# A hybrid decoder layer on eight cores: out-projection by tile, a new order around it, and a search step on two columns

## The diff under test

The out-projection does all four weight blocks for the first tile and then all four for the second, and the last down-projection block counts its first tile as done on its own. ScalarE's epilogues wait for the tile that they read. GO and the norm of O go by tile, and the list that orders O, A, S, GO and O2 is written out anew. At the end of a sequence, 14 of the 16 up-projection blocks stand ahead of AT. The X stage has 12 steps instead of 10, with its norm in three parts. The reciprocal of the first tile's softmax sums is taken at the next tile's first score block. The search does its count and threshold steps for both tiles at once.

```diff
+D_TAIL = 1
+B_UP = 14
     def s_mix(po, pa, p, pf):
-        o, a, t, s = cut("O", po, 5), cut("A", pa, 13), cut("O2", po, 2), cut("S", p, 6)
-        go, gf = cut("GO", po, 1), cut("GF", pf, 1)
-        return (s[0:1] + a[0:1] + s[1:3] + a[1:2] + s[3:4] + gf + o[0:4] + a[2:4] + go + a[4:5] + s[4:5]
-                + a[5:10] + s[5:6] + a[10:12] + o[4:5] + a[12:13] + t[0:2])
...
+    MIX = ("s0 s1 a0 a1 s2 g0 s3 o0 o1 o2 o3 a2 m0 a3 a4 m1 s4 a5 o4 a6 a7 a8 o5 a9 a10 s5 t0 a11 t1 a12")
...
         if first(p) or p >= NP:
-            order += weave(s_AT(p - 1), weave(up, s_X(p - 1, 0, 10)) + weave(dn[0:8], s_X(p - 1, 10, 19))
-                           + cut("AN", p, 2) + dn[8:16])
-            order += s_X(p - 1, 19, 20) + cut("F", p - 2, 1)
+            order += weave(up[0:B_UP], s_X(p - 1, 0, 12))
+            order += weave(s_AT(p - 1), up[B_UP:] + weave(dn[0:8], s_X(p - 1, 12, 23)) + cut("AN", p, 2) + dn[8:16 - D_TAIL])
+            order += dn[16 - D_TAIL:] + s_X(p - 1, 23, 24) + cut("F", p - 2, 1)
...
     # TensorE, stage_O
-            for a in range(2):
-                if cg == 0:
-                    pe.wait_ge(*b_free[2 * a + nh])
-                for c4 in range(4):
-                    mm = e.matmul(out=bb(2 * a + nh), lhsT=mixT[:, 4 * cg + c4, a * 128:(a + 1) * 128],
-                                  rhs=w[:, c4, :], start=(cg == 0 and c4 == 0), stop=(cg == 1 and c4 == 3))
-                b_free[2 * a + nh] = (a_mixss, 2 * p + a + 1)
-            mm.then_inc(p_mix, 1)
+            for a in range(2):
+                for k in range(4):
+                    cg, nh = k // 2, k % 2
+                    w = (weights() if a == 0 else ring[(n0 + k) % N_RING]).rearrange("p (a b) -> p a b", a=4)
...
+                    if a == 1:
+                        mm.then_inc(p_mix, 1)
+                if a == 0:
+                    mm.then_inc(p_mix0, 1)
     # TensorE, stage_D: the same for the last 16 - D_TAIL .. 15 blocks, with p_dn0 after the first tile
...
     # ScalarE, stage_O and stage_F
-                act.wait_ge(p_mix, 4 * (p + 1))
+                act.wait_ge(p_mix0, p + 1)
                 for a in range(2):
+                    if a == 1:
+                        act.wait_ge(p_mix, 4 * (p + 1))
                     e.activation(out=mo[:, a, :], in_=bb(2 * a, 2), func=AF.Copy).then_inc(a_tmpm, 1)
...
     # VectorE, stage_T
+                    dve.wait_ge(v_th, t)
                     for a in range(2):
                         n = (i0 + a + 1) * 128
-                        dve.wait_ge(v_th, 2 * t - 1 + a)
                         e.tensor_scalar(out=junk8[:, a, 0:n], in0=S2[:, a, 0:n], scalar1=thr[:, a:a + 1], scalar2=None,
                                         op0=ALU.is_ge, op1=ALU.add, accum_out=cnt[:, a:a + 1]).then_inc(v_cnt, 1)
-                    for a in range(2):
-                        dve.wait_ge(v_cnt, 2 * t + a + 1)
-                        e.tensor_scalar(out=uw[:, a:a + 1], in0=cnt[:, a:a + 1], scalar1=float(topk) - 0.5,
-                                        scalar2=wtab[:, a, k:k + 1], op0=ALU.is_ge, op1=ALU.mult).then_inc(v_uw, 1)
-                    dve.wait_ge(v_thp, q + 1)
-                    for a in range(2):
-                        dve.wait_ge(v_uw, 2 * t + a + 1)
-                        e.tensor_scalar(out=thr[:, a:a + 1], in0=uw[:, a:a + 1], scalar1=nhalf[:, a, k:k + 1],
-                                        scalar2=thr[:, a:a + 1], op0=ALU.add, op1=ALU.add).then_inc(v_th, 1)
+                        if a == 0:
+                            dve.wait_ge(v_thp, q + 1)
+                            e.tensor_tensor(out=thm, in0=thr, in1=nhalf[:, :, k], op=ALU.add).then_inc(v_thm, 1)
+                    dve.wait_ge(v_cnt, 2 * t + 2)
+                    e.scalar_tensor_tensor(out=uw, in0=cnt, scalar=float(topk) - 0.5, in1=wtab[:, :, k],
+                                           op0=ALU.is_ge, op1=ALU.mult).then_inc(v_uw, 1)
+                    dve.wait_ge(v_uw, t + 1)
+                    dve.wait_ge(v_thm, t + 1)
+                    e.tensor_tensor(out=thr, in0=uw, in1=thm, op=ALU.add).then_inc(v_th, 1)
```

More of the change, by code:

```diff
@@ L254, in build @@
     thr, cnt, uw, tha, thf = sm(2), sm(2), sm(2), sm(2), sm(2)
-    misc = sm(8)
+    thm = sm(2)
     ring = [take(BF16, [128, 2048]) for _ in range(N_RING)]
@@ L422, in build @@
     p_v, a_v, p_z, a_z = sem("p_v"), sem("a_v"), sem("p_z"), sem("a_z")
-    v_thi = sem("v_thi")
+    v_thi, v_thm = sem("v_thi"), sem("v_thm")
     p_idx, a_relu, v_S, v_max, v_T, v_w, v_cnt, v_uw, v_th, v_thp, v_tf, v_negm = (
@@ L444, in build @@
     a_fss, a_r3, a_tmpf, o_gf, o_out = sem("a_fss"), sem("a_r3"), sem("a_tmpf"), sem("o_gf"), sem("o_out")
+    p_mix0, p_dn0 = sem("p_mix0"), sem("p_dn0")
     a_sm, a_sf, d_negs = sem("a_sm"), sem("a_sf"), sem("d_negs")
@@ L470, in s_mix @@
     def s_mix(po, pa, p, pf):
-        o, a, t, s = cut("O", po, 5), cut("A", pa, 13), cut("O2", po, 2), cut("S", p, 6)
-        go, gf = cut("GO", po, 1), cut("GF", pf, 1)
-        return (s[0:1] + a[0:1] + s[1:3] + a[1:2] + s[3:4] + gf + o[0:4] + a[2:4] + go + a[4:5] + s[4:5]
-                + a[5:10] + s[5:6] + a[10:12] + o[4:5] + a[12:13] + t[0:2])
+        out = []
+        for t in MIX.split():
+            k = int(t[1:])
+            st, q = {"s": ("S", p), "a": ("A", pa), "o": ("O", po), "t": ("O2", po), "m": ("GO", po), "g": ("GF", pf)}[t[0]]
+            out += [(st, q, k)] if 0 <= q < NP else []
+        return out
+    MIX = ("s0 s1 a0 a1 s2 g0 s3 o0 o1 o2 o3 a2 m0 a3 a4 m1 s4 a5 o4 a6 a7 a8 o5 a9 a10 s5 t0 a11 t1 a12")
     def s_X(p, lo, hi):
-        return cut("X", p, 20)[lo:hi]
+        return cut("X", p, 24)[lo:hi]
     order = []
@@ L491, in build @@
         else:
[L492 to L495, removed]
+            order += weave(weave(s_I(p), up), s_X(p - 1, 0, 12))
+            both = weave(s_AT(p - 1), dn[0:16 - D_TAIL])
+            h = len(both) * 10 // 20
+            rest = weave(both[0:h], s_X(p - 1, 12, 23))
             rest += weave(both[h:], cut("AN", pa, 2) + cut("SN", p, 1))
-            rest += s_X(p - 1, 19, 20) + cut("F", p - 2, 1)
+            rest += dn[16 - D_TAIL:] + s_X(p - 1, 23, 24) + cut("F", p - 2, 1)
             rest += s_mix(p - 1, pa, p, p - 2)
@@ L539, in build @@
     i0, i1, i2, i3, i4 = (at("WS", 0, 0) + 1, at("A", 1, 9), at("I", 1, 0), at("O", 0, 3), at("D", 0, 4))
-    ig = at("GO", 0, 0) + 1
+    ig = at("GO", 0, 1) + 1
     mid = prep_items(N_PREP0, N_PREP1)
@@ L822, in stage_X @@
         def stage_X(p, k):
-            a, u, k = k // 10, 2 * p + k // 10, k % 10
+            a, u, k = k // 12, 2 * p + k // 12, k % 12
             lo, hi = ((2, 3), (1, 3))[a]
@@ L866, in stage_X @@
                 b_free[hi] = (a_Hn, u + 1)
-            elif k == 9:
+            elif k == 11:
                 pe.wait_ge(a_gn, 2 * (u + 1))
@@ L882, in stage_O @@
         def stage_O(p, k):
-            if k == 4:
+            if k > 0:
                 return
-            cg, nh = k // 2, k % 2
-            w = weights().rearrange("p (a b) -> p a b", a=4)
+            n0 = taken[0]
             pe.wait_ge(o_mixA, 2 * (p + 1))
@@ L889, in stage_O @@
             for a in range(2):
-                if cg == 0:
-                    pe.wait_ge(*b_free[2 * a + nh])
-                for c4 in range(4):
-                    mm = e.matmul(out=bb(2 * a + nh), lhsT=mixT[:, 4 * cg + c4, a * 128:(a + 1) * 128],
-                                  rhs=w[:, c4, :], start=(cg == 0 and c4 == 0), stop=(cg == 1 and c4 == 3))
-                b_free[2 * a + nh] = (a_mixss, 2 * p + a + 1)
-            mm.then_inc(p_mix, 1)
+                for k in range(4):
+                    cg, nh = k // 2, k % 2
+                    w = (weights() if a == 0 else ring[(n0 + k) % N_RING]).rearrange("p (a b) -> p a b", a=4)
+                    if cg == 0:
+                        pe.wait_ge(*b_free[2 * a + nh])
+                    for c4 in range(4):
+                        mm = e.matmul(out=bb(2 * a + nh), lhsT=mixT[:, 4 * cg + c4, a * 128:(a + 1) * 128],
+                                      rhs=w[:, c4, :], start=(cg == 0 and c4 == 0), stop=(cg == 1 and c4 == 3))
+                    if a == 1:
+                        mm.then_inc(p_mix, 1)
+                if a == 0:
+                    mm.then_inc(p_mix0, 1)
+                for nh in range(2):
+                    b_free[2 * a + nh] = (a_mixss, 2 * p + a + 1)
         def stage_O2(p, a):
@@ L920, in stage_D @@
         def stage_D(p, k):
-            fg, nh = k % 8, k // 8
-            w = weights().rearrange("p (a b) -> p a b", a=4)
-            pe.wait_ge(o_aT, 16 * p + 2 * fg + 2)
+            if k > 16 - D_TAIL:
+                return
+            ks = range(k, 16) if k == 16 - D_TAIL else (k,)
+            n0 = taken[0]
             for a in range(2):
[L925 to L931, removed]
+                for k in ks:
+                    fg, nh = k % 8, k // 8
```

(66 more changed lines are left out.)

## The program it belongs to

```python
u = rms_norm(h, norm_pre_mix[i]); proj = u @ w_in[i]
q, k, v, qi, ki, wi, z, xbc, dt = jnp.split(proj, offsets, axis=-1)
# indexer: score = sum_h w[t,h] * relu(qi[t,h] . ki[s]), causal;
# each query keeps its top 256 keys; softmax attention over them with a T5 bias
attn = sparse_attention(q, k, v, qi, layer_norm(ki, ...), wi, rel_bias)
ssd = ssd_mixer(z, xbc, dt, ...)          # Mamba-2, chunks of 128 tokens
mix = jnp.concatenate([attn, ssd], axis=-1) @ w_out[i]
h = h + rms_norm(mix, norm_post_mix[i])
f = rms_norm(h, norm_pre_mlp[i]) @ w_mlp_up[i]
f = jnp.square(jax.nn.relu(f)) @ w_mlp_down[i]
h = h + rms_norm(f, norm_post_mlp[i])
```

## Baseline

| what | value |
|---|---|
| time, median of 3 (lowest to highest) | 2723.9 us (2719.79 to 2724.79) |
| profiled execution, its own time | 2731.59 us |
| its span, slowest core (core 1) | 2730.0 us |
| spans of all cores | 2710.8 to 2730.0 us |
| mean granted TensorE clock, core 1 | 0.891 |
| TensorE busy | 2100.6 us (77%) |
| VectorE busy | 1691.8 us (62%) |
| ScalarE busy | 1566.9 us (57%) |
| GpSimd busy | 1173.4 us (43%) |

### One profiled run, no edit

How to read it: one execution, slowest core, us unless ns; L and a number is a source line. 1 busy time by engine, 2 the same in 40 slices (tenths; PEclk the granted TensorE clock), 3 DMA queues, 4 the chain that set the end, 5 groups by cost and what they waited for, 6 DMA issues and landing times.

```text
span 2730.0 us, 47909 instructions; the slowest of 8 cores (2710.8 to 2730.0 us)
## 1 busy us (share of the span) xinstructions
PE 2100.6 (77%) x14616; PEld 1270.2 (47%) x14616; DVE 1691.8 (62%) x3541; ACT 1566.9 (57%) x2651; POOL 1173.4 (43%) x1072
## 2 busy tenths in 40 slices
PE   3625668989888878846879798989888888882967
PEld 2404526464555536324356464646463635531535
DVE  2166274867879798992004448494959889798000
ACT  4425437576766657553565556566675756653652
POOL 0173635445463615333235463636352543513533
PEclk9758889989999989977989898989899989995979
DMA  9888976655555637423457565656474644632446
GB/s 278 260 273 257 307 234 220 211 191 192 201 186 194 205 109 230 139 93 116 160 187 230 200 218 195 214 192 215 163 233 140 208 153 159 200 101 77 157 153 223
DMA packets 154108, 523.62 MB, mean 192 GB/s; under 512 B 16513, under 2 KB 32001, under 8 KB 151170
## 3 DMA queue, kind: packets, MB, share of 16 engines
q1 hardware_dynamic: 139154, 452.40, 50.4%
q0 software_dynamic: 13552, 56.63, 6.7%
q10 hardware_dynamic: 1152, 11.53, 1.3%
HBM read 468.92 MB, written 42.99 MB: 188 GB/s over the span
## 4 chain that ended last, share of the span: by engine, by line
PE 50%; issue 16%; ACT 14%; DMA 8%; POOL 6%; DVE 3%; SPq 2%; ACTq 0%; POOLq 0%; DVEq 0%
PE be L915 13%; PE be L928 11%; PE be L637 6%; PE be L893 4%; PE al L765 3%; DMA arena<-w_down 3%; PE al L739 2%; SPq L1696 2%; DMA arena<-x 2%; ACT arena L1083 2%; PE al L744 2%; PE al L789 1%; DMA E_d<-arena 1%; POOL arena L1588 1%; ACT arena L1199 1%
## 5 line engine op out<-in xcount | busy, mean ns | idle before, releaser
L1391 DVE TENSOR_SCALAR_CACHE_REDUCE arena<-arena 128x384 int8<-128x384 f32 (+6 forms) x728 | 1048.0, 1477 | 1.5 <-DVE arena L1400 1.5
L1357 DVE SCALAR_TENSOR_TENSOR arena<-al,arena 128x512 f32<-128x512 f32 (+3 forms) x320 | 213.8, 670 | 591.7 <-ACT al L1073 572.0
L915 PE MATMUL be<-arena 128*128 128x256 bf16 x4096 | 523.3, 288 | 10.5 <-ACT arena L1222 9.0
L928 PE MATMUL be<-arena 128*128 128x512 bf16 x2048 | 498.0, 391 | 7.2 <-DMA arena<-wblk 6.4
L1083 ACT ACTIVATE arena<-al 128x1024 bf16<-128x1024 f32 x272 | 278.0, 1022 | 355.8 <-PE al L744 252.7
L915 PEld LDWEIGHTS be<-arena 128*128 128x128 bf16 x4096 | 411.5, 103 | 105.6 <-issue 34.8
L1622 POOL TENSOR_TENSOR arena<-arena 128x512 bf16<-128x512 f32 x256 | 267.1, 1047 | 350.2 <-ACT arena L1222 348.5
L928 PEld LDWEIGHTS be<-arena 128*128 128x128 bf16 x2048 | 203.9, 101 | 262.5 <-issue 43.6
L637 PE MATMUL be<-arena 128*128 128x256 bf16 x2048 | 249.8, 284 | 65.9 <-ACT be L1187 33.6
L1222 ACT ACTIVATE arena<-be 128x512 f32<-128x512 f32 x256 | 152.5, 596 | 248.7 <-PE be L915 235.2
L637 PEld LDWEIGHTS be<-arena 128*128 128x128 bf16 x2048 | 206.4, 102 | 110.7 <-issue 76.2
(11 more groups left out here) (191 smaller groups left out, 3217.5 us busy)
## 6 DMA issues: line engine op xcount, KB each, us to landing
arena<-wblk SPq DMA_DIRECT2D x730, 512.0 KB, 4.7
arena<-x SPq DMA_DIRECT2D x64, 512.0 KB, 5.9
arena<-w_up POOLq DMA_DIRECT2D x16, 1024.0 KB, 12.7
out<-arena SPq DMA_DIRECT2D x32, 512.0 KB, 6.6
wblk<-arena POOLq DMA_DIRECT2D x29, 512.0 KB, 8.9
arena<-w_in ACTq DMA_DIRECT2D x8, 1408.0 KB, 17.9
arena<-w_down POOLq DMA_DIRECT2D x16, 512.0 KB, 10.8
arena<-w_down POOLq DMA_DIRECT2D x8, 1024.0 KB, 11.7
```

Of the source, the lines that this page charges most:

```text
L915: mm = e.matmul(out=bb(k % 2)[:, f * 256:(f + 1) * 256], lhsT=wv[:, kc, f * 128:(f + 1) * 128], rhs=hnT[:, kc, :], start=(kc == 0), stop=( ...
L928: mm = e.matmul(out=bb(2 * a + nh), lhsT=aT[:, 4 * fg + f4, a * 128:(a + 1) * 128], rhs=w[:, f4, :], start=(fg == 0 and f4 == 0), stop=(fg ...
L1357: e.scalar_tensor_tensor(out=Sc, in0=ab(2 * (n % 2) + half)[:, 0:wd], scalar=wI[p % 2][:, a, h:h + 1], in1=pert[:, c:c + wd] if h == 0 els ...
L1391: e.tensor_scalar(out=junk8[:, a, 0:n], in0=S2[:, a, 0:n], scalar1=thr[:, a:a + 1], scalar2=None, op0=ALU.is_ge, op1=ALU.add, accum_out=cn ...
```

## On the chip

Slower: a run takes 2.8% more time than it did.

| | before | after |
|---|---|---|
| time, median | 2724.0 us | 2798.8 us (2792.65 to 2805.8, 4 runs) |
| ratio, 95% interval | | 1.0279 (1.0252 to 1.0305): slower |
| span, slowest core | 2730.0 us | 2791.0 us (core 5) |
| TensorE busy | 2100.6 us | 2078.2 us |
| VectorE busy, instructions | 1691.8 us, 3541 | 1840.0 us, 3177 |

A forecast was written before the change was run, and what follows sets the result against it. TensorE was taken to set the pace in most tile pairs, VectorE's search in the longest. From 2724.0 us, gains of 113 us less 19 us of costs, 94 us, were to give 2632 us, between 2590 and 2692.

The forecast's parts named there:

- The search: VectorE's threshold search: fewer instructions but one dependent chain, 0.05 us more in 156 steps of the long pairs, 8 us lost.
- TensorE sets the pace in most pairs: Where the change acts, TensorE bounds most tile pairs, VectorE's search the longest; gains counted in 11 of 16 pairs.
- The rest of the change: Everything but the search: gains of 46, 24, 10 and 33 us, 113 in all, against 11 us for late weights.
- The mask's wait at the end of each sequence: TensorE's two waits for the search's mask, 54.5 us; 14 up-projection blocks ahead of attention save 23 us each, 46 us.
- The wait for the out-projection's epilogue: Next input projection's first matmuls wait 33.6 us over 13 times; finishing one tile earlier removes about 2.6 us each, 24 us.
- The weights that come late behind it: Out-projection holds four of five weight buffers until its second tile; next weights land late, 1 us a pair, 11 us lost.
- The wait of the normalised rows' transposes: Transposes wait 47.8 us in all; projection work placed around them saves about 3 us a pair, 33 us.
- The wait behind the down-projection's epilogue: Row of 44.8 us; the down-projection's first tile, freed four matmuls earlier, shrinks it by 0.9 us a pair, 10 us.
- The way to a slower kernel that was named: TensorE starves for weights behind the out-projection and ScalarE delays projection evictions, 8 us a pair, about 2745 us; slower 0.07.

## Looking back

### Why the prediction was wrong

The forecast was 2632 us, faster; measured were 2798.8 us, 2.8% slower (ratio 1.0279, 1.0252 to 1.0305).

The main cause: in its new form the threshold search on VectorE is held up by GpSimd. Each halving of the search now has three small instructions on two columns, which read two SBUF tensors each; while GpSimd runs one of its two-tensor instructions (most take 1.0 to 2.4 us), they don't finish until it has. They last up to 2.34 us where 0.16 us is their own time; the small instructions of a halving before, one tensor with per-partition scalars on one column, never passed 0.28 us. The holding adds 235 us to the 14 searches, which grew from 1372 to 1659 us. With the old search put back and everything else of the change kept, the kernel took 2626.1 us, 102 us under the kernel before; the new search alone in the old kernel took 2847.3 us, 119 above it. Holding and chain were told apart by the change with one of its two columns updated, in two forms of the same count and chain of instructions: with two tensors each, held, 2799.8 us; with one tensor each, not held, 2684.1 us. So at least 116 of the 177 us that the new search costs in the new order are the holding. It is the least, as the form that isn't held takes 0.33 us a step more than the old search by its own chain, where the change's form takes only 0.16 us more.

The Trainium skill has this as a rule, in SBUF — State Buffer, section "SBUF: two separate sides": VectorE and GpSimd share a port pair under an exclusive lock, which an instruction of VectorE needs when it runs in a two-port mode, or when it has two SBUF inputs and GpSimd's instruction reads SBUF; the one that starts first keeps it for its whole instruction. By that rule the two-tensor steps must be held, and the trace agrees: of 1702 that began with more than 0.4 us left of a two-tensor instruction of GpSimd, 1699 were held, by the median until 0.02 us after its end. Beside GpSimd's one-tensor instructions on 256 columns (0.84 to 0.91 us) the trace differs from "whole instruction": held steps end 0.43 us before it does. The Trainium skill's VectorE: DVE Perf Modes, section "What auto-detection actually checks", says that an instruction with a single source takes the two-port mode when source and destination lie in SBUF and their outermost dimensions longer than one are both even, or equal. By that two columns take it, and the runs agree: 4.45 us at the longest for one tensor on two columns, against 0.22 us on one. The search's scan has one source and an even number of columns too and wasn't held in any run, so this condition alone doesn't tell for every operation.

Point by point:

- The search was said to cost 0.05 us more a step, in the long pairs alone, 8 us in all. This is the step that failed. It took the old steps' 0.76 us between scans, added something for their dependences, and put the wait of the new forms for GpSimd at nothing. A step grew by 0.79 us in the mean (287 us over 364 steps), and every one of the 14 searches grew, by 13 to 26 us. GpSimd was busy in the very stretch that the 0.76 us came from, but the old one-column form isn't held, so its rows couldn't show it. Rows of the new form could have: in the kernel before, a two-tensor instruction on two columns at the end of each search took 0.16 us in most of them and 2.17 us in the longest case.
- That TensorE sets the pace in most pairs was right for the kernel before and wrong after: the chain of waits, followed back from the last instruction, stands on VectorE for 47% of the span (3% before), and the indexer's matmuls wait 192.9 us for it (37.0 before). From the third search of a sequence on it stands mostly on the search, so a growth by 20 us counts in shorter pairs as well.
- The rest of the change was put at 113 less 11, 102 us. With the old search it gained 102. That the sum came out so closely is luck, as the terms below show. (The terms as stated make 2630 us, not 2632.)
- The mask's wait at the end of each sequence was to be filled by up-projection blocks for 46 us. With the old search kept, moving them back cost 27 us (2652.8 against 2626.1). The wait does vanish (67.1 us come back without the move); that the attention behind it is left with less to weave in is likely, and not shown.
- The wait for the out-projection's epilogue, 33.6 us, is gone, as said. The weights that come late behind it were put at 11 us; TensorE waits 39.2 us for them in the change with the old search, 44.0 in the change, and 1.7 before.
- The wait of the normalised rows' transposes fell from 47.8 to 25.7 us, less than the 33 us said. The wait behind the down-projection's epilogue was to shrink by 10 us and fell from 44.8 to 10.3.
- The way to a slower kernel that was named, weights and evictions at 8 us a pair, is not the one that came: the waits for weights are about the same (39.2 us) in the change with the old search, which is 102 us faster than the kernel before.

### What to carry to other kernels

Before VectorE instructions are merged or given a second tensor operand, look at what GpSimd does beside them: here 364 instructions fewer, of a form that GpSimd can hold, cost 177 us. The row that tells is the spread of a tiny instruction's duration: the forms that were never held stayed within 0.20 to 0.28 us, the held ones had a longest of over ten times their median. And price a new form of instruction from rows of that form, even if they stand elsewhere in the kernel: rows of the old form, read right beside a busy GpSimd, said nothing.

### What the runs showed of the hardware

- Which fp32 instructions of VectorE wait for GpSimd: two SBUF tensors on two columns (longest 2.34 us in the change) or on one (4.45 us, over two instructions of GpSimd that followed each other); one SBUF tensor with constants on two columns, dense or 8 bytes apart (2.35 and 4.45 us); one SBUF tensor with a per-partition scalar on 32 columns (1.31 us, 0.23 at the shortest); not one SBUF tensor on one column with one or two per-partition scalars (0.22 and 0.28 us), nor the scan, one tensor of 384 to 2048 columns with a counted int8 output, whose means are the same in every kernel (2.34 us at 2048 columns before and after).
- The two-tensor form has the shorter time of its own: 0.16 us against 0.21 us for one column with per-partition scalars.
- A held step ends 0.02 us after a two-tensor instruction of GpSimd, and 0.43 us before the record of a one-tensor one on 256 columns ends.
- GpSimd isn't slowed by instructions this small: 1173.4 us busy before, 1173.9 us after.
- Two dependent small steps cost 0.33 us from start to start with two tensors, of which 0.17 us is idle, 65.8 us over the changed kernel; the old search, where the two tiles' steps alternate, was idle for 1.9 us in all before its threshold steps.
